# FFN weight transfers issued as 120 rows and 8 rows in place of 128

**Profiler page.** How to read it: one execution, slowest core, us unless ns; L and a number is a source line. 1 busy time by engine, 2 the same in 40 slices (tenths; PEclk the granted TensorE clock), 3 DMA queues, 4 the chain that set the end, 5 groups by cost and what they waited for, 6 DMA issues and landing times.

```text
span 315.2 us, 8723 instructions; the slowest of 8 cores (306.8 to 315.2 us)
## 1 busy us (share of the span) xinstructions
PE 294.9 (94%) x3860; PEld 213.6 (68%) x3860; DVE 139.6 (44%) x354; ACT 112.2 (36%) x243; POOL 57.2 (18%) x122
## 2 busy tenths in 40 slices
PE   7699999997999999999999999999699979998992
PEld 2244644575798889667578875667599968695940
DVE  0978759740561528622407232553203331533440
ACT  3425673644332030312423768334104311211331
POOL 9420097139401001520130600000000000000000
PEclk9699999999999999999999999999956999999998
DMA  7799608059100017530000399999999999991001
GB/s 209 260 298 308 248 24 243 3 150 314 71 2 0 2 56 214 137 133 2 2 0 3 114 289 309 337 326 334 353 324 353 295 349 349 347 335 77 6 0 33
DMA packets 6404, 56.84 MB, mean 180 GB/s; under 512 B 864, under 2 KB 864, under 8 KB 2912
## 3 DMA queue, kind: packets, MB, share of 16 engines
q1 hardware_dynamic: 6368, 56.30, 55.0%
HBM read 56.03 MB, written 0.26 MB: 179 GB/s over the span
## 4 chain that ended last, share of the span: by engine, by line
PE 87%; ACT 3%; DVE 3%; issue 3%; DMA 2%; SPq 0%; DVEq 0%; ACTq 0%
PE ps L625 83%; PE ps L730 3%; DMA hT<-frame 2%; DVE hT L1378 1%; PE ps L696 1%; DVE gkv L1340 1%; ACT L1253 0%; ACT L1049 0%; ACT arena L1056 0%; DVE gkv L1674 0%; DVE arena L1488 0%; ACT mov L1318 0%; DVE smx L1631 0%; ACT gkv L1100 0%; DVE gkv L1483 0%
## 5 line engine op out<-in xcount | busy, mean ns | idle before, releaser
L625 PE MATMUL ps<-hT,ring 128*64 128x66 f32 (+2 forms) x432 | 74.2, 350 | 3.1 <-DVE hT L1378 2.8
L625 PEld LDWEIGHTS ps<-hT,ring 128*64 128x64 f32 (+1 forms) x432 | 35.6, 155 | 32.5 <-issue 25.3
L625 PEld LDWEIGHTS ps<-arena 128*64 128x64 f32 (+1 forms) x828 | 32.8, 142 | 8.9 <-issue 7.1
L625 PE MATMUL ps<-arena 128*64 128x64 f32 (+1 forms) x828 | 37.3, 230 | 0.0
L625 PE MATMUL ps<-ring,hT 128*128 128x256 f32 x128 | 30.2, 385 | 0.0
L625 PEld LDWEIGHTS ps<-ring,hT 128*128 128x128 f32 x128 | 23.6, 190 | 4.9 <-issue 1.7
L1529 DVE TENSOR_TENSOR arena<-ps,const 128x512 f32<-128x512 f32 x12 | 8.3, 691 | 37.1 <-PE ps L625 37.1
L1310 ACT ACTIVATE magz<-const,vec 128x64 f32<-128x64 f32 x44 | 11.7, 336 | 34.7 <-DVE const L1657 34.7
L1056 ACT ACTIVATE arena<-ps 64x512 f32<-64x512 f32 x24 | 14.2, 590 | 27.6 <-PE ps L730 27.4
L1663 DVE SCALAR_TENSOR_TENSOR magz<-const,vec,magz 128x64 f32<-128x64 f32 x88 | 18.2, 279 | 12.5 <-ACT magz L1310 12.5
L1657 DVE TENSOR_TENSOR const<-ps,cqs 128x264 f32<-128x264 f32 x11 | 4.8, 433 | 39.4 <-PE ps L625 39.4
(11 more groups left out here) (302 smaller groups left out, 445.2 us busy)
## 6 DMA issues: line engine op xcount, KB each, us to landing
ring<-weights SPq DMA_DIRECT2D x11, 2048.0 KB, 16.3
arena<-weights SPq DMA_DIRECT2D x6, 2048.0 KB, 17.8
spare<-weights SPq DMA_DIRECT2D x2, 2048.0 KB, 14.4
hT<-weights SPq DMA_DIRECT2D x2, 2048.0 KB, 16.0
hT<-frame SPq DMA_DIRECT2D x8, 256.0 KB, 7.1
ring<-weights SPq DMA_DIRECT2D x4, 512.0 KB, 10.8
rot<-weights SPq DMA_DIRECT2D x2, 1024.0 KB, 14.1
s5w<-weights SPq DMA_DIRECT2D x2, 1024.0 KB, 16.6
```

The source lines that it names most:

```text
L625: return pe.matmul(out, lhsT, rhs, start=start, stop=stop)
```

**Timings so far.**

| what | value |
| --- | --- |
| time, median of 3 runs | 314.94 us |
| time of the profiled execution | 317.12 us |
| its span, slowest core (core 3) | 315.2 us |
| spans of the 8 cores | 306.8 to 315.2 us |
| mean granted clock, core 3 / other cores | 0.964 / 0.978 to 0.992 |
| TensorE (PE) busy | 294.9 us, 94% |
| PE's share of the chain that ended last | 87% (issue 3%, DMA 2%) |
| weight units of 2 MB, from issue to landing | 14.4 to 17.8 us, medians by buffer |
| the last transfer, 1 MB into the ring | 16.2 us |

**Reference program.**

```python
D_MODEL, SEQ, D_FF, FFN_CONV = 1024, 512, 2816, 3

def hybrid_layer(x, ...):
    h = rmsnorm(x, norm1_g)
    proj = h @ w_in
    ...                                    # o_a, o_b, o_c, o_d: four mixers, 256 columns each
    x = x + jnp.concatenate([o_a, o_b, o_c, o_d], axis=-1) @ w_out
    h = rmsnorm(x, norm2_g)
    gate, val = jnp.split(causal_dwconv(h @ ffn_w_up, ffn_conv_w), 2, axis=-1)
    return x + (jax.nn.silu(gate) * val) @ ffn_w_down
```

**Modification.** Every FFN transfer but the first is issued as two, rows 0 to 119 and rows 120 to 127 of the same unit, with 16 added to the slot's semaphore by each. The awaited counts are raised to match.

```diff
+SPREAD = 120
 ...
         def loaded(u):
 
-            return slot_loaded[slot_of[u]], 16 * len(slots[slot_of[u]]) * turn[u]
+            parts = sum(2 if v > U_FFN0 else 1 for v in range(u + 1) if slot_of[v] == slot_of[u])
+            return slot_loaded[slot_of[u]], 16 * len(slots[slot_of[u]]) * parts
 ...
                     m = n if u < UNITS - 1 else min(n, D * (JF - DPU * (DOWNS - 1)) - n * i)
-                    if m > 0:
+                    if m > 0 and u > U_FFN0:
+                        for rows_ in (slice(0, SPREAD), slice(SPREAD, P)):
+                            sp.dma_start(piece[rows_, 0:m], a["weights"][u][rows_, n * i:n * i + m]).then_inc(loaded(u)[0], 16)
+                    elif m > 0:
                         sp.dma_start(piece[:, 0:m], a["weights"][u][:, n * i:n * i + m]).then_inc(loaded(u)[0], 16)
```

**Forecast.** The prediction took TensorE, running dry when code arrives late behind weights, as the bound, not the weights. 314.9 us less about 4.5 us of waits and 2 us of clock gave 308.5 us, range 304.5 to 315.5.

**After the run.** Run time went up by 17.9%.

| | before | after |
| --- | --- | --- |
| time, median | 315.61 us (4 runs, 314.54 to 317.26) | 370.84 us (4 runs, 370.54 to 371.11) |
| ratio, 95% interval | | 1.1786 (1.1735 to 1.1837) |
| span of the slowest core | 315.2 us (core 3) | 369.3 us (core 0) |
| TensorE, idle for nothing that the profile shows, from 176 us on | 5.4 us in 4 waits | 30.9 us in 12 waits |
| TensorE, idle for weights, from 176 us on | 0 | 11.5 us |

The kernel is slower by 55 us.

What follows compares the result with a forecast made beforehand.

Steps and rivals of the forecast that it cites:

- What bounds the kernel before: From 180 to 285 us: TensorE's 5.4 us in four waits, read as late code, limits; FFN weights do not end last.
- the fourth wait: One of four TensorE waits for nothing the profile shows, 5.4 us together, all claimed to stand on a full DMA.
- the wait at 226.9 us: TensorE wait behind which the granted clock was claimed to be 0.50 for 8 us, about 4 us of work.
- if code travels there: Condition on the last engine, freed of weights: if it carries code, most of the 5.4 us of waits goes.
- the gain of 4.5 us of waits and 2 us of clock: TensorE's claimed saving, about 4.5 us of waits and 2 us of clock, taken from 314.9 us.
- The stream should keep its rate: FFN weight loads: nine rows for eight cap the stream at an estimated 363 GB/s, above 332 GB/s under load.
- The fallback: If the weight stream loses rate: 12.5% of the hundred microseconds of loads is 13 us, still inside the slack.
- the slack: At the end of the weights: last unit lands some 16 us after 271.8 us, read from 307.6 us; nearly 20 us.
- The strongest way to the other side: Code on an engine with nine rows: waits grow by an eighth, lower clock oftener, about 317 us; slower had chance 0.16.

**Why the prediction was wrong.**

The prediction was 308.5 us, and the kernel took 370.84 us against 315.61 us. The main cause: as transfers of 120 rows and 8 rows, each 16 KB row of weights takes 1.235 us on its DMA engine in place of 0.67 us (medians), and the weight stream falls from about 332 GB/s to between 187 and 200 GB/s. TensorE's code comes over one of these slower engines, so its waits for code grow from 5.4 to 30.9 us, the late weights add 11.5 us, and its busy time grows by 17 us at a mean granted clock of 0.86 against 0.94. That a row takes twice as long because the rows are dealt out so that two engines write over one path into SBUF is inferred from the runs below; no trace shows the paths.

1. **What bounds the kernel before, TensorE and its waits for code and not the weights: right.** In the kernel before TensorE never waited for FFN weights. All 19 of its waits of 0.9 us or more for nothing shown, on eight cores, ended 0.7 to 1.6 us after a 16 KB packet of code had landed, and all 63 in the changed kernel at 1.3 to 2.1 us. With the weights sent by 8 rows, four apart, over eight engines that do not carry TensorE's code, these waits were gone on all cores, and on the slowest TensorE ran at full clock from 200 to 260 us. Two readings were rough: the DMA share beside the fourth wait was 0.78 and not full, and the clock of 0.50 behind the wait at 226.9 us lasted 13.7 us and not 8.

2. **Code would gain from the engine that is set free, "if code travels there": it does not.** While a code packet was under way, all 16 weight engines were busy at 0.06 of the moments before (0.74 overall), and all 15 at 0.09 after (0.81 overall): one is missing in both. The engine that the change freed is not the one that carries TensorE's code, so the gain of 4.5 us of waits and 2 us of clock did not come. It was written as a condition, but the sum was taken as if it held. The trace of before could have told that code takes the place of one weight engine, though not which.

3. **"The stream should keep its rate", capped at 363 GB/s by nine rows on eight engines: the step that failed.** It took each engine's speed as its own and counted only rows. With the 120 rows alone, eight to each of 15 engines and none uneven, the stream ran at 211 GB/s and the kernel took 354.43 us. With 64 and 64 rows on all 16 engines it ran at 215 GB/s and the kernel took 355.31 us. Two engines to a path at 0.611 us a row give 16 x 16 KB / 1.222 us = 215 GB/s. With the split made by columns, all 128 rows in each transfer, it was 340 GB/s and 317.05 us, so neither the second transfer nor its issue counts; with the rows spaced 20 KB apart in device memory, in place of 16 KB, it was still 198 GB/s and 371.78 us, so that spacing isn't the cause. With rows four apart on eight engines the row was back at 0.611 us. A limit on the whole stream is out too: with at most six rows under way, 11 of 62 rows still took over 1.1 us in the 64 and 64 kernel, against 0 of 48 in the kernel before. The Trainium skill, DMA: Bandwidth & Descriptors, section "The descriptor swizzle", says that a transfer to 128 partitions has each engine write to one port of its own. By that rule a full-height transfer is the favourable case, and the rates agree. That other heights are dealt in plain blocks of rows is my inference from the rates.

4. **The fallback, "12.5% of the loads is 13 us, still inside the slack": the slack was real, the size was not.** The last weights landed at 358.6 us in place of 287.6 us, 71 us later and not 13. With 64 and 64 rows, at 215 GB/s, no core waited for weights, though the stream had lost a third of its rate, because TensorE itself had become late for want of code. At 187 to 200 GB/s the slack was used up and 11.5 us of waits came on the slowest core, all near the end. The uneven deal matters here, second in rank: 371 us against 355 us with the even split into 64 and 64. From 345 to 358.6 us the stream ran at 117 GB/s with a DMA share of 0.45, about seven engines, which fits the eight engines finishing their ninth rows.

5. **The strongest way to the other side: right in kind, far too small in size.** It named growing waits for code and a lower clock, by an eighth, at 317 us. The waits grew nearly sixfold, from 5.4 to 30.9 us. A wait for code is what is left after a lead: rows of twice the time lengthen the whole fetch, and the lead does not grow with it. That last sentence is argued. What is measured is that single waits grew from 2.0 us to as much as 5.0 us and their number from 4 to 12, and that with 16 neighbouring rows to a transfer, at 162 GB/s, they reached 49.6 us.

What stays open: transfers of 16 neighbouring rows ran at 162 GB/s on the slowest core, and the kernel took 391.12 us, where engines in step, four to a path, would give 107 GB/s. How far engines on one path drift apart is not settled.

**What to carry to other kernels.**

Load tiles of 128 rows with transfers over all 128 rows; cut a transfer by columns (317 us here) rather than by rows (355 to 391 us). Before any scheme that keeps a DMA engine free, ask two things of a trace: how many engines are busy beside a code packet, and what one row of the new shape takes against its fastest. A slower weight stream can cost much more through the code that shares its engines than through late weights.

**What the runs showed of the hardware.**

- Eight DMA engines with rows four apart moved as much as 15 with the 120 rows: 194 GB/s at a share of 0.51 against 187 to 200 GB/s at 0.94 to 0.96. A full DMA share says that engines are occupied, not that they move much.
- SyncE issued transfers of 8 rows every 0.67 us when it waited for nothing else, 10.65 us for a unit of 2 MB, a ceiling of 197 GB/s for that stream.
- TensorE's code came in 30 packets of 16 KB in every kernel. A packet took a median of 0.95 us beside the old stream and 1.33 us beside the changed one, on core 3 before and core 0 after. TensorE resumed 0.7 to 2.1 us after such a packet had landed.
